# The bias of the compressed attention branch: added by TensorE into the accumulator instead of by VectorE into the probabilities

## The chip, the core and the metric

The kernel runs on one core of one Trainium2 chip. The metric is the time of one execution on the device in microseconds. The kernel before took 2542.52 us (median of 3 runs, 2541.4 to 2544.51). One of these executions was profiled; all durations below come from it. Matmul is TensorE (PE in the profile; its weight loads are listed apart as PEld), elementwise work is VectorE (DVE), activations are ScalarE (ACT), and GpSimd (POOL) does some elementwise work and issues the small transfers. SyncE (SP) issues the weight transfers.

## The reference, cut to what matters

The program is one step of a two-layer decoder trunk for 512 prompt tokens and 8 sample tokens: a pooling layer, a shared K/V projection, and one layer of sparse attention with three branches (compressed, selected, window). The change is in the compressed branch of the prompt tokens. There are 16 query heads in 4 groups, head size 128, and 31 compressed keys; compressed key n ends at position 16 n + 31.

```python
def compressed_branch(qg, qpos, kc, vc, rel_bias):
    end = jnp.arange(n_cmp, dtype=jnp.int32) * CMP_STRIDE + CMP_LEN - 1
    dist = qpos[:, None] - end[None, :]
    vis = dist >= 0
    bias = rel_bias[rel_bucket(dist)].transpose(2, 0, 1).reshape(N_KV, GROUP_REP, Tq, n_cmp)
    s = jnp.einsum('bqgrd,bngd->bgrqn', qg, kc).astype(jnp.float32) * SCALE + bias
    p = jax.nn.softmax(jnp.where(vis, s, NEG_INF), axis=-1)
    p = jnp.where(jnp.any(vis, axis=-1)[:, None], p, 0.0)
    o = jnp.einsum('bgrqn,bngd->bqgrd', p.astype(vc.dtype), vc)
    return o, p
```

## The kernel before

The dense products (input and output projections of both layers and the K/V projection) run in fp32 by a split: each weight tile is written as a rounded high part by ScalarE (`w_hi`, line 933) and a remainder by VectorE (`w_lo`, line 1278), the activations likewise (`h_hi`, `h_lo`), and TensorE adds three products of these parts, each over 260 of the 520 token columns (line 2003, function `quad`). A quad is one weight tile of 512 rows by 256 columns: 48 such matmuls.

The attention layer is a loop of 8 turns (`heads`), each for two query heads. A turn has 16 quads; after the fourth quad and every second one from there TensorE does the scores of one head and branch (`scores`, `u` from 0 to 5, `u < 2` the compressed branch), later the transposes of its probabilities (`turn`) and the product with the values (`values`). The engines run through written-out lists of steps and wait for each other by semaphores; there is no scheduler. VectorE does for each `u` the steps `softmax` and `factor` between two of its `w_lo` tiles, ScalarE the exponential, GpSimd the product with the row factor (line 877 for the compressed branch).

In the compressed branch of before, TensorE writes for each of the 4 tiles of 128 query rows the scores against the visible keys only: 7, 15, 23 and 31 of them (line 2140), side by side in the bank `work0` (`S[0]`). VectorE fills the 124 columns of `probs` with -1e30 (line 1639), adds bank and bias in four instructions (line 1642; the bias is read with a stride of 16 from `bias_heads`, the table that all branches use), takes the row maxima (line 1644) and subtracts them (line 1645).

The bias tables come from `g_scr`, in DRAM, which holds each head's bias by distance twice, falling and then rising (`GLEN` is 1025; a distance below zero holds -1e30). GpSimd copies it into `b_scr` in four transfers in the first output projection, each behind a wait for TensorE (line 804), and loads two heads of it per turn (line 864). The semaphore `hd_in` counts the four loads of a turn (two value groups, the bias, the compressed values), 16 each; TensorE and VectorE wait for it at `u == 0`.

Of the kernel before, what the change touches and what calls it, by code (L numbers as in the profile page):

```python
# [17 lines left out]
ALU = mybir.AluOpType  # L18
ACT = mybir.ActivationFunctionType
AX = mybir.AxisListType  # L20

P = 128
# [159 lines left out]
def build(nc, ins, outs):  # L182
# [4 lines left out]
    with ExitStack() as ctx:  # L187
# [141 lines left out]
        assert cursor[0] <= c_at  # L329
        cursor[0] = c_at + TS * P * 4  # L330
        QS = place("q_heads", [P, 2, TP])
        VCG = place("vc_group", [NCMP, P])
        GT = place("gate_rows", [P, NT, 48])
        assert cursor[0] <= c_norm_end, (cursor[0], c_norm_end)
# [70 lines left out]

        g_scr = dram("g_scr", (NH, 2 * GLEN))
        b_scr = dram("b_scr", (NH, P, 512))
        x_scr = dram("x_scr", (P, KT * T))
        vc_scr = dram("vc_scr", (NCMP, NKV * P))
        kcs_scr = dram("kcs_scr", (TS, P, NKV * NCMP))  # L410
# [292 lines left out]
        def _(pool):  # L703
# [88 lines left out]
            for c in range(4):  # L792
                pool.wait_ge(acc_free, 2 * (D_MIX + 2 * c + 2))
                pool.dma_start(flat(X[:, 4 * c:4 * c + 4, :]), x_scr[:, 4 * c * T:4 * (c + 1) * T]).then_inc(s_x1[c], 16)

            pool.dma_start(pool_s[0][:, 0:PB - 1, :], A["state_pool"][0][:, 1:PB, :]).then_inc(s_copy, 16)
            for g in range(NKV):

# [34 lines left out]
            pool.dma_start(KCS[:, :, :], kcs_scr.rearrange("b p n -> p b n")).then_inc(s_cin[0], 16)  # L833
            pool.wait_ge(h_ready, 3 * KT)
            pool.wait_ge(s_xs, 16)
            pool.wait_ge(s_bscr, 16 * (NH // 4))
            for s in range(4):

                pool.wait_ge(tm_out[s], 16 * len([n for n in range(25) if n % 4 == s]))
# [14 lines left out]
            def head_loads(i):  # L854

                wait(pool, c_done, 6 * i)
                g = i // 2
                gd = lambda w: w.rearrange("(t p) (g d) -> g p t d", p=P, d=P)
                for br, v in enumerate((kv_out_p[3], kv_out_p[5])):
                    src = gd(v)  # L860
                    src = src[bass.ds(g, 1)] if not isinstance(g, int) else src[g:g + 1]
                    pool.dma_start(VG[:, br, :, :], src.rearrange("o p t d -> (o p) t d")).then_inc(hd_in, 16)
                h2 = lambda w: (w[bass.ds(i * 2, 2)] if not isinstance(i, int) else w[2 * i:2 * i + 2]).rearrange("h p n -> p h n")
                pool.dma_start(BH[:, :, :], h2(b_scr)).then_inc(hd_in, 16)
                if isinstance(i, int) and i == 0:
                    pool.wait_ge(s_vcp, 16)
                vs = vc_scr.rearrange("n (g d) -> g n d", d=P)
                vs = vs[bass.ds(g, 1)] if not isinstance(g, int) else vs[g:g + 1]
                pool.dma_start(VCG[:, :], vs.rearrange("o n d -> (o n) d")).then_inc(hd_in, 16)
                if isinstance(i, int) and i == 0:  # L870
                    gates_out()

                for u in range(6):
                    n = 6 * i + u
                    pool.wait_ge(r_ready, n + 1)
                    if u < 2:
                        last = nc.gpsimd.tensor_tensor(  # L877
                            PR[:, 0:NT * NCMP].rearrange("p (t n) -> p t n", n=NCMP), PR[:, 0:NT * NCMP].rearrange("p (t n) -> p t n", n=NCMP),
                            STAT[:, 8:12].unsqueeze(2).broadcast_to([P, NT, NCMP]), ALU.mult)
                    else:  # L880
                        at = 0
                        for t in range(NT):
                            w = P * (t + 1)
                            last = nc.gpsimd.tensor_tensor(PR[:, at:at + w], PR[:, at:at + w],  # L884
                                                           STAT[:, 8 + t:9 + t].broadcast_to([P, w]), ALU.mult)
                            at += w
                    last.then_inc(p_ready, 1)
# [382 lines left out]
        def _(dve):  # L1270
# [357 lines left out]
            def softmax(i, u):  # L1628
                n, br, hh = 6 * i + u, u // 2, u % 2
                dve.wait_ge(a_done, n + 1)  # L1630
                if u == 0:
                    dve.wait_ge(hd_in, 64 * (i + 1))

                wait(dve, b_done, n)
                if u < 2:


                    pr = PR[:, 0:NT * NCMP].rearrange("p (t n) -> p t n", n=NCMP)
                    o(V.memset(PR[:, 0:NT * NCMP], NEG))
                    for t in range(NT):  # L1640
                        w, at = 8 * t + 7, (3 - t) * P + CL - 1
                        last = V.tensor_tensor(pr[:, t, 0:w], S[0][:, NCMP * t:NCMP * t + w], BH[:, hh, at:at + CS_ * (w - 1) + 1:CS_], ALU.add)
                    o(last)
                    o(V.tensor_reduce(STAT[:, 0:4], pr, AX.X, ALU.max))
                    V.tensor_tensor(pr, pr, STAT[:, 0:4].unsqueeze(2).broadcast_to([P, NT, NCMP]), ALU.subtract).then_inc(negm, 1)
                else:
                    where = (S[1][:, 384:512], S[2][:, 0:256], S[1][:, 0:384], S[0][:, :])

                    V.memset(STAT[:, 12:13], 0.0)
                    for t in range(NT):  # L1650
                        w = P * (t + 1)
                        at = W_AT[t] * P
                        last = V.tensor_tensor_reduce(PR[:, at:at + w], where[t], BH[:, hh, (3 - t) * P:512], 1.0, -3e38,  # L1653
                                                      ALU.add, ALU.max, STAT[:, t:t + 1])
                    o(last)
                    V.tensor_scalar(STAT[:, 0:4], STAT[:, 0:4], -1.0, None, ALU.mult).then_inc(negm, 1)  # L1656
# [192 lines left out]
        def _(pe):  # L1849
# [272 lines left out]
            def scores(i, u):  # L2122
                n, br, hh = 6 * i + u, u // 2, u % 2
                g = i // 2
                if br == 0:

                    pe.wait_ge(acc_free, 2 * (D_H + 4 * i) + hh + 1)
                if u == 0:

                    pe.wait_ge(hd_in, 64 * (i + 1))  # L2130

                wait(pe, pt_ready, n)
                wait(pe, pt2_ready, 4 * i + max(0, u - 2))
                qs = lambda t: QS[:, hh, P * t:P * t + P]
                if br == 0:
                    at = g * NCMP
                    kc = KCP[:, bass.ds(at, NCMP)] if not isinstance(at, int) else KCP[:, at:at + NCMP]
                    for t in range(NT):
                        w = 8 * t + 7
                        last = mm_(S[0][:, NCMP * t:NCMP * t + w], qs(t), kc[:, 0:w], start=True, stop=True)  # L2140
                else:
                    kt_ = KS if br == 1 else KW
                    kt_ = dyn(kt_, g)
                    where = (S[1][:, 384:512], S[2][:, 0:256], S[1][:, 0:384], S[0][:, :])
                    for t in (3, 2, 1, 0):
                        last = mm_(where[t], qs(t), kt_[:, :, 0:P * (t + 1)].rearrange("p o t -> p (o t)"), start=True, stop=True)  # L2146
                last.then_inc(a_done, 1)
# [179 lines left out]
```

## Time and profile before

| | |
|---|---|
| median of 3 runs | 2542.52 us |
| profiled execution, its own time | 2544.51 us |
| its span | 2542.6 us |
| TensorE matmul busy | 2454.8 us, 97% |
| TensorE weight load busy | 2281.5 us, 90% |
| VectorE busy | 909.5 us, 36% |
| ScalarE busy | 747.5 us, 29% |
| GpSimd busy | 372.8 us, 15% |
| granted TensorE clock, mean | 0.989 |

The span is the time from the first to the last instruction; the 1.9 us between it and the execution's time lie outside. Busy times of matmuls overlap one another, since they are pipelined: the time that one takes of the engine is the distance between the starts of two, not its own duration. One fp32 matmul of the source appears as two weight loads and two matmuls; a transpose appears as one of each. A form such as `31*128 31x512` is the stationary operand (31 partitions, 128 columns) and then the moving one.

### The profile page before, as it was taken

The page shows a single profiled execution, that of the slowest core. Times are in us where ns is not written, and L with a number is a line of the kernel's source. Part 1 is how long each engine was busy: PE and PEld are TensorE (multiplying, and loading weights), DVE is VectorE, ACT ScalarE, POOL GpSimd, SP SyncE. Part 2 cuts the span into 40 slices and gives each one's busy share as a digit, 9 for nine tenths or more (in the row PEclk, how much of TensorE's full clock was granted, in tenths as well). Part 3 has the DMA queues.
Part 4 walks back from the last instruction along what each step waited for, and adds up shares of the span by engine and source line. Part 5 has one row for each costly group of instructions (what it writes and reads, how often), then busy time and mean ns, then how long its engine had stood idle before and what let it go on. Part 6 is the DMA issues. An engine that isn't in the chain of part 4 may idle for free.

```text
span 2542.6 us, 49315 instructions
## 1 busy us (share of the span) xinstructions
PE 2454.8 (97%) x20784; PEld 2281.5 (90%) x20784; DVE 909.5 (36%) x1669; ACT 747.5 (29%) x1243; POOL 372.8 (15%) x501
## 2 busy tenths in 40 slices
PE   7998999999999999999999999999999999998996
PEld 6887888888999999999999999999998989867995
DVE  1235111221263353332634333333334343454334
ACT  1125121111232231111533333343424243432223
POOL 2002000691000000010312020101111111213000
PEclk9999999999999999999999999999999999999998
DMA  9985867676553445553532322323232323396221
GB/s 328 332 301 194 257 221 229 190 231 220 179 177 120 128 170 185 177 199 101 157 92 76 84 78 76 85 72 91 69 91 68 93 63 96 125 352 235 91 91 67
DMA packets 323999, 393.48 MB, mean 155 GB/s; under 512 B 21046, under 2 KB 287542, under 8 KB 321922
## 3 DMA queue, kind: packets, MB, share of 16 engines
q1 hardware_dynamic: 308738, 328.72, 40.6%
q0 software_dynamic: 15072, 61.92, 7.1%
q8 instruction: 157, 2.57, 0.4%
q14 instruction: 32, 0.26, 0.0%
HBM read 369.96 MB, written 42.69 MB: 162 GB/s over the span
## 4 chain that ended last, share of the span: by engine, by line
PE 90%; DVE 3%; DMA 2%; ACT 2%; issue 2%; SPq 1%; POOL 0%; DVEq 0%; ACTq 0%; POOLq 0%
PE acc L2003 69%; PE work L1924 4%; PE out_acc L2177 3%; PE work L1871 2%; PE work L2146 2%; PE work L2163 1%; PE work L2208 1%; PE acc L1871 1%; PE work L1912 1%; PE out_acc L2174 1%; DMA ada<-in_w_ada 1%; PE acc L2221 1%; DMA out<-token_rows 1%; ACT probs L1183 1%; PE work L2140 1%
## 5 line engine op out<-in xcount | busy, mean ns | idle before, releaser
L2003 PE MATMUL acc<-h_hi,w_hi 128*128 128x260 f32 x4896 | 1009.2, 287 | 20.1 <-DVE w_lo L1278 11.2
L2003 PE MATMUL acc<-h_hi,w_lo 128*128 128x260 f32 x4896 | 988.6, 284 | 0.0
L2003 PE MATMUL acc<-h_lo,w_hi 128*128 128x260 f32 x4896 | 987.4, 283 | 0.0
L2003 PEld LDWEIGHTS acc<-h_hi,w_hi 128*128 128x128 f32 x4896 | 756.2, 189 | 60.7 <-issue 55.4
L1278 DVE TENSOR_TENSOR w_lo<-raw,w_hi 128x1024 fp32r<-128x1024 f32 (+1 forms) x316 | 403.9, 1279 | 1045.6 <-ACT w_hi L933 1041.1
L2003 PEld LDWEIGHTS acc<-h_hi,w_lo 128*128 128x128 f32 x4896 | 757.5, 189 | 0.0
L2003 PEld LDWEIGHTS acc<-h_lo,w_hi 128*128 128x128 f32 x4896 | 756.6, 189 | 0.0
L933 ACT ACTIVATE w_hi<-raw 128x1024 fp32r<-128x1024 f32 (+1 forms) x316 | 332.7, 1053 | 1131.0 <-PE acc L2003 1122.1
L884 POOL TENSOR_TENSOR probs<-probs,row_stats 128x128 f32<-128x128 f32 (+3 forms) x128 | 110.2, 891 | 451.4 <-DVE row_stats L1667 451.4
L1924 PE MATMUL work<-rows_T_early,w_c_early 128*128 128x124 f32 x960 | 114.2, 278 | 0.7 <-ACT rows_T_early L977 0.7
L1924 PEld LDWEIGHTS work<-rows_T_early,w_c_early 128*128 128x128 f32 x960 | 111.7, 195 | 1.1 <-DVE rows_T_early L1351 1.1
L1183 ACT ACTIVATE probs<-probs,row_stats 128x128 f32<-128x128 f32 (+3 forms) x128 | 70.5, 552 | 70.0 <-DVE row_stats L1656 70.0
L2177 PE MATMUL out_acc<-probs_T,v_group 128*128 128x512 f32 (+3 forms) x256 | 76.0, 440 | 0.7 <-DVE o_times_z L1692 0.2
L1871 PE MATMUL work<-ada,c_cols 128*32 128x256 f32 x1024 | 70.0, 391 | 6.2 <-DMA ada<-in_w_ada 3.5
L2177 PEld LDWEIGHTS out_acc<-probs_T,v_group 128*128 128x128 f32 x256 | 46.1, 189 | 29.4 <-issue 18.4
L1679 DVE COPY probs_T<-work 128x512 f32<-128x512 f32 x32 | 22.1, 692 | 108.6 <-PE work L2163 108.6
L1219 ACT ACTIVATE z_silu<-acc 128x260 f32<-128x260 f32 x96 | 31.7, 382 | 80.8 <-PE acc L2003 80.8
L1653 DVE CUSTOM_DVE_ANT_0 probs<-work,bias_heads 128x128 f32<-128x128 f32 (+3 forms) x128 | 55.0, 486 | 0.0
L1912 PE MATMUL work<-consts,pages_early 128*128 128x128 f32 x256 | 35.7, 285 | 16.2 <-DMA pages_early<-in_cache_k_cmp 14.0
L1871 PEld LDWEIGHTS work<-ada,c_cols 128*32 128x32 f32 x1024 | 27.0, 110 | 26.7 <-DMA ada<-in_w_ada 4.0
L977 ACT ACTIVATE rows_T_early<-work 128x512 f32<-128x512 f32 x32 | 19.1, 596 | 105.5 <-PE work L1912 105.5
L877 POOL TENSOR_TENSOR probs<-probs,row_stats 128x124 f32<-128x124 f32 x16 | 6.2, 391 | 295.8 <-DVE row_stats L1671 295.8
(325 smaller groups left out, 1852.0 us busy)
## 6 DMA issues: line engine op xcount, KB each, us to landing
ada<-in_w_ada SPq DMA_DIRECT2D x192, 512.0 KB, 4.7
raw<-in_w_in_b SPq DMA_DIRECT2D x128, 512.0 KB, 3.9
raw<-in_w_in_a SPq DMA_DIRECT2D x64, 512.0 KB, 5.0
raw<-in_w_kv SPq DMA_DIRECT2D x48, 512.0 KB, 3.5
raw<-in_w_out_a SPq DMA_DIRECT2D x32, 512.0 KB, 3.5
raw<-in_w_out_b SPq DMA_DIRECT2D x32, 512.0 KB, 3.3
x_scr<-x POOLq DMA_DIRECT2D x2, 4160.0 KB, 14.3
pages_early<-in_cache_k_cmp SPq DMA_DIRECT2D x32, 256.0 KB, 4.2
```

Of the source, the lines that this page charges most:

```text
L884: last = nc.gpsimd.tensor_tensor(PR[:, at:at + w], PR[:, at:at + w], STAT[:, 8 + t:9 + t].broadcast_to([P, w]), ALU.mult)
L933: nc.scalar.activation(HI[j % 2][:, :, 0:n], RAW[j][:, :, 0:n], ACT.Copy).then_inc(hi_ready, 1)
L1183: last = nc.scalar.activation(PR[:, at:at + w], PR[:, at:at + w], ACT.Exp, bias=STAT[:, t:t + 1], accum_out=STAT[:, 4 + t:5 + t])
L1219: nc.scalar.activation(ZB[:, blk - 1, mm, half * HT:(half + 1) * HT], D[2 * mm + half][:, 0:HT], ACT.Silu)
L1278: V.tensor_tensor(LO[j % 2][:, :, 0:n], RAW[j][:, :, 0:n], HI[j % 2][:, :, 0:n].bitcast(F32), ALU.subtract).then_inc(lo_ready, 1)
L1653: last = V.tensor_tensor_reduce(PR[:, at:at + w], where[t], BH[:, hh, (3 - t) * P:512], 1.0, -3e38, ALU.add, ALU.max, STAT[:, t:t + 1])
L1871: last = mm_((D[2], D[3], S[2])[min(s, 2)][32 * g:32 * g + 32, 256 * half:256 * half + 256], CTF[:, k, :], ADA[b][:, g, :], start=(k == 0) ...
L1912: last = tr(S[g % 2][:, P * t:P * t + P], pg[:, t, P * g:P * g + P], ident)
L1924: last = mm_((S[2] if bank == 2 else D[3])[:, 0:NKV * NCMP], w1[kv][:, l, :], at, start=(l == 0), stop=(l == CL - 1))
L2003: last = mm_(out[half][0:n, 0:HT], part[slot][:, kk, cols_], src[:, k, half * HT:(half + 1) * HT], start=(first and part is HI and src is ...
L2146: last = mm_(where[t], qs(t), kt_[:, :, 0:P * (t + 1)].rearrange("p o t -> p (o t)"), start=True, stop=True)
L2177: last = mm_(O[:, P * j:512], VG[:, br - 1, j, :], PT[:, at:at + 512 - P * j], start=(j == 0), stop=(j == 3), skip_group_check=True)
```

## The change

The bias of the compressed branch gets a table of its own, keys on the partitions and queries along the row: `c_scr` in DRAM (16 heads, 31 keys, 512 queries), written by one more transfer from GpSimd, and `bias_cmp` (`BC`) on chip, loaded for two heads in each turn by a fifth load that `hd_in` counts. In `scores`, each of the four tiles now takes two matmuls into the same 31 columns: first `BC` as the stationary operand against the 31 by 31 identity, which writes the transposed bias, and then the queries against all 31 keys, added to it. VectorE's fill and its four additions go; the row maxima and the subtraction read the bank directly. `vc_group` and `gate_rows` move up by the size of `BC` on chip.

```diff
@@ buffers
         QS = place("q_heads", [P, 2, TP])
+        BC = place("bias_cmp", [NCMP, 2, TP])
         VCG = place("vc_group", [NCMP, P])
...
+        c_scr = dram("c_scr", (NH, NCMP, TP))
@@ GpSimd
+            pool.dma_start(c_scr, bass.AP(tensor=g_scr.tensor, offset=GLEN + 481, ap=[[2 * GLEN, NH], [-16, NCMP], [1, TP]])).then_inc(s_bscr, 16)
             pool.dma_start(pool_s[0][:, 0:PB - 1, :], A["state_pool"][0][:, 1:PB, :]).then_inc(s_copy, 16)
...
-            pool.wait_ge(s_bscr, 16 * (NH // 4))
+            pool.wait_ge(s_bscr, 16 * (1 + NH // 4))
...
                 pool.dma_start(BH[:, :, :], h2(b_scr)).then_inc(hd_in, 16)
+                pool.dma_start(BC[:, :, :], h2(c_scr)).then_inc(hd_in, 16)
@@ VectorE, softmax
                 if u == 0:
-                    dve.wait_ge(hd_in, 64 * (i + 1))
+                    dve.wait_ge(hd_in, 80 * (i + 1))
...
                 if u < 2:
+                    sc = S[0][:, 0:NT * NCMP].rearrange("p (t n) -> p t n", n=NCMP)
                     pr = PR[:, 0:NT * NCMP].rearrange("p (t n) -> p t n", n=NCMP)
-                    o(V.memset(PR[:, 0:NT * NCMP], NEG))
-                    for t in range(NT):
-                        w, at = 8 * t + 7, (3 - t) * P + CL - 1
-                        last = V.tensor_tensor(pr[:, t, 0:w], S[0][:, NCMP * t:NCMP * t + w], BH[:, hh, at:at + CS_ * (w - 1) + 1:CS_], ALU.add)
-                    o(last)
-                    o(V.tensor_reduce(STAT[:, 0:4], pr, AX.X, ALU.max))
-                    V.tensor_tensor(pr, pr, STAT[:, 0:4].unsqueeze(2).broadcast_to([P, NT, NCMP]), ALU.subtract).then_inc(negm, 1)
+                    o(V.tensor_reduce(STAT[:, 0:4], sc, AX.X, ALU.max))
+                    V.tensor_tensor(pr, sc, STAT[:, 0:4].unsqueeze(2).broadcast_to([P, NT, NCMP]), ALU.subtract).then_inc(negm, 1)
@@ TensorE, scores
-                    pe.wait_ge(hd_in, 64 * (i + 1))
+                    pe.wait_ge(hd_in, 80 * (i + 1))
...
                     for t in range(NT):
-                        w = 8 * t + 7
-                        last = mm_(S[0][:, NCMP * t:NCMP * t + w], qs(t), kc[:, 0:w], start=True, stop=True)
+                        out = S[0][:, NCMP * t:NCMP * t + NCMP]
+                        mm_(out, BC[:, hh, P * t:P * t + P], ident[0:NCMP, 0:NCMP], start=True, stop=False)
+                        last = mm_(out, qs(t), kc, start=False, stop=True)
```

On TensorE, the first call of `scores` for the compressed branch, between the fourth and the fifth quad of the first turn. Before (`kc_prompt_T` are the compressed keys, `q_heads` the queries):

```order
L2003 MATMUL acc<-h_hi,w_lo_56 128x260 x2
L2140 MATMUL work<-kc_prompt_T,q_heads 128x7
L2140 MATMUL work<-kc_prompt_T,q_heads 128x15
L2140 MATMUL work<-kc_prompt_T,q_heads 128x23
L2140 MATMUL work<-kc_prompt_T,q_heads 128x31
L2003 MATMUL acc<-h_hi,w_hi_53 128x260 x2
```

The same place in the changed kernel (lines are its own; line 2001 there is the line 2003 of before):

```order
L2001 MATMUL acc<-h_hi,w_lo_56 128x260 x2
L2138 MATMUL work<-consts,bias_cmp 128x31
L2139 MATMUL work<-kc_prompt_T,q_heads 128x31
L2138 MATMUL work<-consts,bias_cmp 128x31
L2139 MATMUL work<-kc_prompt_T,q_heads 128x31
L2138 MATMUL work<-consts,bias_cmp 128x31
L2139 MATMUL work<-kc_prompt_T,q_heads 128x31
L2138 MATMUL work<-consts,bias_cmp 128x31
L2139 MATMUL work<-kc_prompt_T,q_heads 128x31
L2001 MATMUL acc<-h_hi,w_hi_53 128x260 x2
```

Four matmuls have become eight, alternating between a stationary operand of 31 partitions (`bias_cmp`) and one of 128 (`q_heads`).

On VectorE, the first `softmax` and `factor` of the first turn, between two `w_lo` tiles. Before:

```order
L1278 TENSOR_TENSOR w_lo_56<-raw_50,w_hi_54 128x1024
L1639 MEMSET probs 128x124
L1642 TENSOR_TENSOR probs<-work,bias_heads 128x7
L1642 TENSOR_TENSOR probs<-work,bias_heads 128x15
L1642 TENSOR_TENSOR probs<-work,bias_heads 128x23
L1642 TENSOR_TENSOR probs<-work,bias_heads 128x31
L1644 TENSOR_REDUCE row_stats<-probs 128x4
L1645 TENSOR_TENSOR probs<-probs,row_stats 128x124
L1663 TENSOR_REDUCE row_stats<-probs 128x4
```

In the changed kernel:

```order
L1282 TENSOR_TENSOR w_lo_56<-raw_50,w_hi_54 128x1024
L1642 TENSOR_REDUCE row_stats<-work 128x4
L1643 TENSOR_TENSOR probs<-work,row_stats 128x124
L1661 TENSOR_REDUCE row_stats<-probs 128x4
L1662 RECIPROCAL row_stats<-row_stats 128x4
```

Five instructions have gone, and the two that follow read the bank `work` where they read `probs`.

## Rows read from the trace of the kernel before

**Rows 1.** The page: busy times, the granted clock by slice, and the chain.

```profile
PE 2454.8 (97%) x20784; PEld 2281.5 (90%) x20784; DVE 909.5 (36%) x1669; ACT 747.5 (29%) x1243; POOL 372.8 (15%) x501
...
PEclk9999999999999999999999999999999999999998
...
PE 90%; DVE 3%; DMA 2%; ACT 2%; issue 2%; SPq 1%; POOL 0%; DVEq 0%; ACTq 0%; POOLq 0%
```

**Rows 2.** Windows: stretch, busy (instructions) by engine, granted clock, DMA share, GB/s.

```profile
750.00:830.00 80.00, 80.00 (x668) 80.00 (x668) 26.97 (x43) 17.86 (x20) 2.20 (x2) 1.00 0.43 133
...
1400.00:2150.00 750.00, 744.86 (x5623) 691.56 (x5622) 278.99 (x640) 268.53 (x530) 104.97 (x133) 1.00 0.28 80
2150.00:2300.00 150.00, 145.27 (x1441) 119.37 (x1443) 68.42 (x162) 53.91 (x109) 32.72 (x47) 0.99 0.66 231
```

**Rows 3.** Instructions by form of TensorE, 1285 to 2150 us: busy us, mean ns, idle before.

```profile
L2003 PE MATMUL acc<-h_hi,w_hi 128*128 128x260 f32 x1846 | 382.5, 288 | 3.8 <-issue 3.8
...
L2140 PE MATMUL work<-kc_prompt_T,q_heads 128*128 128x31 f32 x4 | 0.8, 275 | 0.0
```

**Rows 4.** Instructions by form of VectorE, the same stretch.

```profile
L1642 DVE TENSOR_TENSOR probs<-work,bias_heads 128x31 f32<-128x31 f32 x15 | 2.9, 196 | 0.0
...
L1639 DVE MEMSET probs<- 128x124 f32 x15 | 2.4, 162 | 0.0
```

**Rows 5.** DMA issues of the page: KB each, median us from issue to landing.

```profile
raw<-in_w_out_a SPq DMA_DIRECT2D x32, 512.0 KB, 3.5
...
b_scr<-g_scr POOLq DMA_DIRECT2D x4, 1024.0 KB, 15.8
...
bias_heads<-b_scr POOLq DMA_DIRECT2D x8, 512.0 KB, 4.6
```

**Rows 6.** Timeline of GpSimd: the first copy into the old table, and the loads of the second turn.

```profile
790.43 1.11 POOL L804 DMA_DIRECT2D b_scr<-g_scr  x1 [41.89 <-PE acc L2003]
...
1392.09 0.54 POOL L869 DMA_DIRECT2D vc_group<-vc_scr  x1
```

**Rows 7.** Timeline of TensorE: the second turn's first call of line 2140.

```profile
1411.95 0.74 PE L2140 MATMUL work<-kc_prompt_T,q_heads 128*128 x6
```

**Rows 8.** Timeline of TensorE's two parts around one call of line 2140 (start us, us).

```profile
1292.36 0.29 PE L2003 MATMUL acc<-h_hi,w_lo 128*128 128x260 f32 x1
...
1292.37 0.98 PEld L2140 LDWEIGHTS work<-kc_prompt_T,q_heads 128*128 128x128 f32 x8
...
1293.27 0.19 PEld L2003 LDWEIGHTS acc<-h_hi,w_hi 128*128 128x128 f32 x1
...
1293.50 0.29 PE L2003 MATMUL acc<-h_hi,w_hi 128*128 128x260 f32 x1
```

**Rows 9.** Timeline around one call of line 2177, whose stationary operand has 128 partitions.

```profile
1343.18 0.28 PE L2003 MATMUL acc<-h_hi,w_lo 128*128 128x260 f32 x1
1343.29 0.19 PEld L2177 LDWEIGHTS out_acc<-probs_T,v_group 128*128 128x128 f32 x1
1343.82 0.59 PE L2177 MATMUL out_acc<-probs_T,v_group 128*128 128x512 f32 x1
1344.25 0.49 PE L2177 MATMUL out_acc<-probs_T,v_group 128*128 128x384 f32 x1
```

**Rows 10.** Timeline around one call of line 2174, whose stationary operand has 31 partitions.

```profile
1311.84 0.28 PE L2003 MATMUL acc<-h_hi,w_lo 128*128 128x260 f32 x1
1312.05 0.18 PEld L2174 LDWEIGHTS out_acc<-probs_T,vc_group 31*128 31x128 f32 x1
1312.16 0.18 PEld L2174 LDWEIGHTS out_acc<-probs_T,vc_group 31*128 31x128 f32 x1
1312.59 0.59 PE L2174 MATMUL out_acc<-probs_T,vc_group 31*128 31x512 f32 x1
1313.10 0.19 PEld L2003 LDWEIGHTS acc<-h_hi,w_hi 128*128 128x128 f32 x1 [0.76 <-issue]
```

**Rows 11.** Instructions by form of TensorE over the whole span.

```profile
L2227 PE MATMUL acc<-kc_sample_T,q_one_sample 128*32 128x31 f32 x64 | 2.0, 195 | 0.0
```

## The prediction

> **What bounds the kernel now.** I read the page first. TensorE is busy 2454.8 us, 97% of the span, the clock row shows nines, and 90% of the chain of work that ended last is TensorE's [rows 1]. Then the windows, since the change lies in one stage. The attention turns run from about 1290 to 2180 us. From 1400 to 2150 us TensorE is busy 744.86 of 750.00 us at a granted clock of 1.00, VectorE 278.99 us and GpSimd 104.97 us [rows 2]. So in that stage every piece of time added on TensorE is added to the span, and what leaves VectorE was covered by quads. From 1285 to 2150 us the largest idle time that the forms of TensorE show is 3.8 us, put down to issue and not to VectorE [rows 3]. The profiled execution took 2544.51 us, its span 2542.6, and the median of the three runs is 2542.52, 2 us below it. I work out a difference and put it on the median.
>
> **VectorE's share of the change.** Removed per call of the compressed branch are a fill of 162 ns and four additions, of which the widest takes 196 ns [rows 4]. That is at most 162 + 4 x 196 = 946 ns, and 15 us over the 16 calls. There are 16 calls, two heads in each of 8 turns. On the path this is worth 0: VectorE has 471 us free of the 750, and the quads of TensorE lie over it. The bounds are 0 and -5 us, as TensorE has only 750.00 - 744.86 = 5.1 us of idle time in the stage that anything could give back [rows 2]. The maxima and the subtraction now read the bank instead of on-chip memory. The trace has neither in that form; the additions that read the bank are the nearest row, and their 196 ns for 31 columns against 162 ns for the fill of 124 shows nothing that could grow past the cover. I take 0.
>
> **The transfers.** The copy into the new table has 496 pieces of 2 KB, the size of one of the four copies into the old table, which take 15.8 us to land [rows 5]. It is issued about 745 us, and before the first of those four, at 790.43 us, GpSimd waits 41.89 us for TensorE [rows 6], so about 1.1 us more of issuing is covered. The new traffic falls where TensorE is busy 80.00 of 80.00 us with the DMA engines at 0.43 [rows 2]. The weight tiles that TensorE needs there land in 3.5 us [rows 5]. Each is requested about three quads ahead, and a quad is 48 matmuls at a distance of 0.12 us (80.00 us over the 668 of the first window [rows 2]), 5.8 us, so the lead is 17 us. Even beside a copy of 15.8 us they are in time: the old copies of the same size run later in that same stretch and TensorE does not stop. I take 0, and as an upper bound one copy's 15.8 us exposed. In each turn the fifth load adds an issue of about 0.7 us on GpSimd, between the bias and the compressed values. In the second turn the last load is issued at 1392.09 us [rows 6] and TensorE first needs the set at 1411.95 us [rows 7]. The gap is 20 us, and a load four times as large as the new one lands in 4.6 us [rows 5]. The new wait adds 0. Queued behind it on TensorE would be the scores and the next quad, and what covers it is the first four quads of the turn.
>
> **TensorE's share: the loads.** This is the term that counts. In a call of before, the eight weight loads start at 1292.37 us and the next quad's load at 1293.27, so one takes 0.90 / 8 = 0.11 us, although the widest of the matmuls has only 31 columns [rows 8]. The matmuls themselves need far less: two instructions of line 2177 are 0.43 us apart for 512 columns [rows 9], which makes 0.026 us for 31. The call is therefore bound by its weight loads, and widening 7, 15 and 23 columns to 31 costs nothing. The call takes from the end of the last matmul of the quad (1292.36 + 0.12 = 1292.48) to the start of the next quad's first. The second of that quad starts at 1293.50, the first 0.12 earlier at 1293.38, so it is 0.90 us [rows 8]. The change adds four fp32 matmuls, hence eight loads. A load of 31 partitions is not shorter than one of 128: the two of line 2174 start at 1312.05 and 1312.16, again 0.11 us apart [rows 10]. Eight loads add 8 x 0.11 = 0.89 us to a call and 14.2 us to the kernel.
>
> **TensorE's share: the alternation.** Line 2174 is the only place in the turns where the stationary operand has 31 partitions, and it stands between quads of 128. The last matmul before it starts at 1311.84 and is through at 1311.96, but the first load starts at 1312.05: a gap of 0.09 us. On the other side its second matmul starts at 1312.59, is through 0.43 later at 1313.02, and the load of the next quad starts at 1313.10: 0.08 us, and that load was not done ahead either (the row says 0.76 us of idle time) [rows 10]. Line 2177 has 128 partitions and no such gap: the quad's last matmul is through at 1343.18 + 0.12 = 1343.30, and the load starts at 1343.29 [rows 9]. So going from one kind of stationary operand to the other costs about 0.085 us in which neither part of TensorE does anything, and the last short matmul cannot hide under a load. The Trainium skill (TensorEngine Tiling (Array Packing), Key Properties) says that changing the tiling mode, not just the tile, drains TensorE; by that rule, which these gaps bear out, each alternation here pays, and the rule speaks against a change that puts eight of them into each call.
>
> After the change each group is two loads, the tail of the second matmul, and the gap: 0.22 + 0.026 + 0.085 = 0.331 us. The call starts after the entering gap (1292.48 + 0.09 = 1292.57 on the clock of [rows 8]), has seven groups that end in a gap (2.32 us, to 1294.89), and then two loads and the load of the next quad (0.33 us, to 1295.22). That is 2.74 us for 0.90, or +1.84 us per call. Over 16 calls it is 29.4 us, of which 14.2 are loads and 15.2 the eight changes of kind per call.
>
> The trace has no alternation at this pace, so both ends are needed. From below: the gaps vanish when the matmuls are short, and 14.2 us stay. From above: each group waits for the whole recorded life of its last matmul, 0.275 us for 31 columns [rows 3], instead of 0.111. Then seven groups are 0.495 us, plus 0.17 us on entering and 0.33 at the end, 3.97 us in all; that is +3.07 per call and 49 us. I take the middle, as the gaps of [rows 10] are the nearest rows, and the same on both sides.
>
> **Sum.** 0 (VectorE) + 0 (transfers) + 14.2 + 15.2 = 29 us: 2544.5 + 29 = 2574 us for an execution like the profiled one, and 2542.5 + 29 = 2571.5 us on the median, 1.2% slower. Nothing behind the stage can take it back, since the window after it (2150 to 2300 us) starts with TensorE busy 145.27 of 150.00 us [rows 2] and its transfers are asked for by TensorE's own progress, so they shift with it.
>
> **Rivals.**
> - *Loads only.* The gap belongs to something else in line 2174, such as its wait for the transposed probabilities, and alternating costs only the loads: 2542.5 + 14 = 2557 us. For it: line 2174 is one place. Against it: the gap is on both sides, and the quad behind waits for the same kind of semaphore as the one behind line 2177.
> - *A longer drain.* Each change of kind waits for the end of the last matmul in full: 2542.5 + 49 = 2592 us. For it: the engine must be empty. Against it: the gap after 512 columns is only 0.08 us.
> - *The addition is hidden.* The new loads slip under the neighbours, as those of the quads do (two loads in 0.24 us beside two matmuls), and TensorE's other work pays nothing: 2542.5 us. For it: the new operand touches 31 partitions only. Against it: line 2140 shows its loads one behind the other with nothing over them [rows 8].
> - *Faster.* In each call the chain from scores to probabilities on VectorE is 0.9 us shorter. If the 5.1 us of idle time of TensorE in the stage came from that chain, and the added matmuls fit into the time in which TensorE waits for it, the kernel would take 2537 us. It decides where TensorE waits at the transposes of the compressed probabilities for GpSimd's product, and it needs the added work to stay under 0.3 us per call, what 5.1 us give over 16 calls. The rows show no such wait.
> - *The clock falls.* Short matmuls let the granted clock drop from 2.4 to 1.2 GHz behind each call. If it were at half over one quad behind each, that is 16 x 5.8 = 92 us more. Against it: the stage from 2150 to 2300 us, shows 0.99 [rows 2], although short matmuls such as the 64 of line 2227, of 31 columns each, lie in it [rows 11]. A partial fall is in the upper tail.
>
> **How the numbers follow.** My forecast (25 to 35 us added) has 0.55, loads only 0.20, the longer drain 0.11, the clock 0.03, hidden 0.06, faster 0.05. The predicted time is the likeliest, 2571 us. The range has to hold 8 in 10: the forecast, most of loads only (from 2556) and the nearer part of the longer drain (to 2586). About 0.2% (5 us) is what a measurement of this kernel can tell from no change. Slower than that: 0.55 + 0.20 + 0.11 + 0.03 = 0.89; within it 0.07, and faster 0.04.
>
> **What the changed profile would show.** Between the last matmul of the fourth quad and the first of the fifth there are 2.7 us instead of 0.90, with 16 loads; right if loads of `bias_cmp` and of `q_heads` come in pairs 0.11 us apart and pair to pair 0.33 us. If pair to pair is 0.22, loads only holds; at 0.5 the longer drain. TensorE's clock from 1400 to 2180 us stays at 1.00, VectorE's busy time falls by 11 to 15 us, and TensorE's instructions grow by 128 loads and 128 matmuls. The window from 750 to 830 us still shows TensorE full. The prediction is wrong if the turns end less than 10 us later, or if TensorE waits for `hd_in` or for weight tiles where it did not.

## The result and the profile after

The changed kernel takes 2586.81 us (median of 4 runs, 2580.05 to 2588.58) where the kernel before takes 2543.52. Over the recorded executions (the changed kernel has 26, from 2577 to 2589 us, with a median of 2584.5) the ratio is 1.0162, with a 95% interval of 1.0147 to 1.0175: slower by 37 to 45 us, 41 in the middle. The profiled execution took 2579.59 us with a span of 2577.8, 35 us over the one before.

The page of the changed kernel, the lines that answer to those of [rows 1]:

```profile
PE 2487.6 (96%) x20912; PEld 2307.1 (89%) x20912; DVE 898.6 (35%) x1589; ACT 747.2 (29%) x1243; POOL 382.0 (15%) x510
...
PEclk9999999999999999999999999999999999999998
...
PE 90%; DVE 3%; issue 2%; DMA 2%; SPq 2%; ACT 1%; POOL 0%; DVEq 0%; ACTq 0%; POOLq 0%
```

TensorE has 128 loads and 128 matmuls more and is still 90% of the chain. VectorE is 10.9 us less busy, GpSimd 9.2 us more.

Windows that hold the 16 calls of the compressed scores, from the start of the first into the last one (in the changed kernel the window ends 0.4 us before that call does), first before, then after:

```profile
1292.40:2149.20 856.80, 851.45 (x6419) 789.73 (x6417) 320.76 (x741) 308.33 (x611) 122.53 (x155) 1.00 0.29 80
```

```profile
1286.90:2181.80 894.90, 888.35 (x6543) 820.12 (x6542) 312.88 (x667) 308.84 (x611) 131.65 (x162) 0.99 0.28 78
```

The stretch is 38.1 us longer, 3 us more than the spans differ. The changed kernel reaches it 5.5 us earlier: up to there the trace's clock record has 17 us at the lower of its two levels, where that of the kernel before has 27, which by an estimate is worth 5 us, half of the difference. In the stretch the mean granted clock is 0.99 where it was 1.00.

The first call of the changed kernel on the timeline of weight loads:

```profile
1286.45 0.31 PEld L2001 LDWEIGHTS acc<-h_hi,w_lo 128*128 128x128 f32 x2
1286.91 0.29 PEld L2138 LDWEIGHTS work<-consts,bias_cmp 31*128 31x128 f32 x2
1287.24 0.30 PEld L2139 LDWEIGHTS work<-kc_prompt_T,q_heads 128*128 128x128 f32 x2
1287.58 0.29 PEld L2138 LDWEIGHTS work<-consts,bias_cmp 31*128 31x128 f32 x2
1287.91 0.30 PEld L2139 LDWEIGHTS work<-kc_prompt_T,q_heads 128*128 128x128 f32 x2
...
1289.26 0.30 PEld L2139 LDWEIGHTS work<-kc_prompt_T,q_heads 128*128 128x128 f32 x2
1289.47 0.30 PEld L2001 LDWEIGHTS acc<-h_hi,w_hi 128*128 128x128 f32 x2
```

And the matmuls at its two ends:

```profile
1286.70 0.29 PE L2001 MATMUL acc<-h_hi,w_lo 128*128 128x260 f32 x1
...
1289.82 0.28 PE L2001 MATMUL acc<-h_lo,w_hi 128*128 128x260 f32 x1
```

Pair to pair is 0.335 us, where [rows 8] had 0.22 for two loads. The last matmul of the quad is through at 1286.70 + 0.12 = 1286.82; the third of the next quad starts at 1289.82, so its first started at 1289.58. The call takes 2.76 us for 0.90, +1.86 us.

The clock around a later call (1534.4 to 1537.2 us) of the changed kernel, in windows with the granted clock third from the end:

```profile
1530.00:1534.00 4.00, 4.00 (x36) 4.00 (x35) 1.08 (x1) 0.73 (x3) 0.00 (x0) 1.00 0.38 102
1534.00:1537.40 3.40, 3.40 (x24) 2.97 (x23) 1.23 (x1) 2.77 (x5) 0.00 (x0) 1.00 0.10 34
1537.40:1541.00 3.60, 3.60 (x21) 3.60 (x21) 1.36 (x6) 0.48 (x2) 0.39 (x1) 0.57 0.51 146
```

Right behind the call the clock falls to its lower level, 1.2 GHz, and the next quad runs 21 matmuls in 3.6 us where 36 go into 4.0. What it costs is read from the two quads between this call and the next, from their first row to their last, before and then after:

```profile
1533.30 0.49 PE L2003 MATMUL acc<-h_hi,w_hi 128*128 128x260 f32 x2
...
1545.09 0.41 PE L2003 MATMUL acc<-h_hi,w_lo 128*128 128x260 f32 x2
```

```profile
1537.03 0.49 PE L2001 MATMUL acc<-h_hi,w_hi 128*128 128x260 f32 x2
...
1550.34 0.40 PE L2001 MATMUL acc<-h_hi,w_lo 128*128 128x260 f32 x2
```

That is 13.31 us where it was 11.79: 1.5 us for one fall of 3.4 us. The trace's clock record has five such falls in the stretch, all behind calls; the kernel before has none there. A sixth stands behind the sixteenth call, just outside the stretch:

```profile
2183.10:2186.40 3.30, 3.30 (x17) 3.30 (x17) 0.79 (x4) 0.28 (x1) 0.39 (x1) 0.50 0.58 159
```

Together: 16 x 1.86 - 0.4 = 29.4 us for the calls in the window, 5 x 1.5 = 7.5 for the falls, and 1.4 us for the idle time at the start of each loop turn that the trace puts down to issue (0.59 to 1.09 us a turn, together 5.2, where the kernel before has 3.8; a second record of the changed kernel has 4.7, so this term is partly scatter). That is 38.3 us beside the 38.1 measured.

### The profile page after: what moved, and what is told of

Read it like the earlier page. It is cut to its first block, busy times and chain, and to the rows that moved or that the text cites. A ratio compares the mean times of both kernels' runs of the same rounds, so it can differ in the third digit from the quotient of the medians.

```text
span 2577.8 us, 49490 instructions
## 1 busy us (share of the span) xinstructions
PE 2487.6 (96%) x20912; PEld 2307.1 (89%) x20912; DVE 898.6 (35%) x1589; ACT 747.2 (29%) x1243; POOL 382.0 (15%) x510
## 4 chain that ended last, share of the span: by engine, by line
PE 90%; DVE 3%; issue 2%; DMA 2%; SPq 2%; ACT 1%; POOL 0%; DVEq 0%; ACTq 0%; POOLq 0%
PE acc L2001 68%; PE work L1922 4%; PE out_acc L2176 3%; PE work L1869 2%; PE work L2145 2%; PE work L2162 1%; PE work L2207 1%; PE acc L1869 1%; PE work L1910 1%; PE work L2139 1%; PE work L2138 1%; PE out_acc L2173 1%; PE acc L2220 1%; DMA out<-token_rows 1%; DMA ada<-in_w_ada 1%
## 5 line engine op out<-in xcount | busy, mean ns | idle before, releaser
L1910 PE MATMUL work<-consts,pages_early 128*128 128x128 f32 x256 | 36.6, 290 | 17.0 <-DMA pages_early<-in_cache_k_cmp 12.7
L1910 PEld LDWEIGHTS work<-consts,pages_early 128*128 128x128 f32 x256 | 30.6, 149 | 22.7 <-issue 17.2
## 6 DMA issues: line engine op xcount, KB each, us to landing
x_scr<-x POOLq DMA_DIRECT2D x2, 4160.0 KB, 14.4
```

What stands on the lines that cost most here:

```text
L1910: last = tr(S[g % 2][:, P * t:P * t + P], pg[:, t, P * g:P * g + P], ident)
```

## The experiments

The edits are against the changed kernel, unless the text says otherwise; those that leave out matmuls (e3, e7, e9) leave out bias and mask, or scores, and serve for the time alone. Falls of the clock are counted in the stretch from first to last call. A call is measured as above, from the end of the quad before to the start of the next.

**e1: the bias padded to 128 partitions.** No change of kind is left; the number of matmuls stays.

```diff
-        BC = place("bias_cmp", [NCMP, 2, TP])
+        BC = place("bias_cmp", [P, 2, TP])
...
+            o(nc.gpsimd.memset(BC[:, :, :], 0.0))
...
-                        mm_(out, BC[:, hh, P * t:P * t + P], ident[0:NCMP, 0:NCMP], start=True, stop=False)
+                        mm_(out, BC[:, hh, P * t:P * t + P], ident[:, 0:NCMP], start=True, stop=False)
```

> The bias table is padded with zeros to 128 partitions, so that the added matmuls have a stationary operand of 128 partitions (against the first 31 columns of the 128 by 128 identity) like those of the queries; their number stays. Theory A (the prediction's, plus the falls of the clock seen in the profile after): per call 0.90 + 8 x 0.11 = 1.8 us, every load 0.11 us behind the one before, no gap; +14 us for the kernel, 2557 to 2559 us, and few or no falls of the clock in the turns. Rival B (a change of kind costs nothing; the loads and something else, such as accumulation into the same columns or the clock, make up the 2.76 us of a call): the call stays at 2.7 us and the time at 2580 to 2589 us.

Measured: 2561.91 us beside 2545.9 for the kernel before, ratio 1.0071 (1.0051 to 1.0090): 16 us more in the medians, where 14 were expected. Its weight loads on the timeline:

```profile
1290.32 0.31 PEld L2140 LDWEIGHTS work<-consts,bias_cmp 128*128 128x128 f32 x2
1290.55 0.30 PEld L2141 LDWEIGHTS work<-kc_prompt_T,q_heads 128*128 128x128 f32 x2
1290.78 0.30 PEld L2140 LDWEIGHTS work<-consts,bias_cmp 128*128 128x128 f32 x2
```

And the matmuls at its two ends:

```profile
1290.19 0.41 PE L2003 MATMUL acc<-h_hi,w_lo 128*128 128x260 f32 x2
...
1292.47 0.41 PE L2003 MATMUL acc<-h_lo,w_hi 128*128 128x260 f32 x2
```

Pair to pair is 0.22 us, the call 1.80 us (1290.43 to 1292.23). The number of loads, the order and the accumulation are those of the changed kernel, and a load takes 0.11 us in both; the call is 0.96 us shorter. That is the price of eight changes of kind, 0.12 us each. (The moving operand, the identity, goes from 31 to 128 partitions with the stationary one; the two are not told apart.) No falls of the clock. Rival B is out, and so is a wait between two matmuls on the same columns.

**e2: the four bias matmuls first, then the four of the queries.**

```diff
                     for t in range(NT):
-                        out = S[0][:, NCMP * t:NCMP * t + NCMP]
-                        mm_(out, BC[:, hh, P * t:P * t + P], ident[0:NCMP, 0:NCMP], start=True, stop=False)
-                        last = mm_(out, qs(t), kc, start=False, stop=True)
+                        mm_(S[0][:, NCMP * t:NCMP * t + NCMP], BC[:, hh, P * t:P * t + P], ident[0:NCMP, 0:NCMP], start=(t == 0), stop=False,
+                            skip_group_check=True)
+                    for t in range(NT):
+                        last = mm_(S[0][:, NCMP * t:NCMP * t + NCMP], qs(t), kc, start=False, stop=(t == NT - 1), skip_group_check=True)
```

> The four matmuls of the bias first, then the four of the queries: same matmuls, same operands of 31 and 128 partitions, but two changes of kind per call instead of eight. Theory A: 8 loads, tail and gap, 8 loads, and an entering gap: the call is 0.09 + 0.88 + 0.03 + 0.085 + 0.88 + 0.11 = 2.07 us for the 2.76 of after, so +1.17 us per call against before, +19 us, 2562 us without falls of the clock. Rival B (a change of kind costs nothing): 2.76 us, as after. Rival C (it is the alternation of two matmuls on the same 31 columns, each waiting for the result of the one before): also near 2 us here, but then e1, which keeps that order, stays at 2.7 us.

Measured: 2565.3 us, ratio 1.0081 (1.0060 to 1.0102), no falls.

```profile
1287.61 0.96 PEld L2137 LDWEIGHTS work<-consts,bias_cmp 31*128 31x128 f32 x8
1288.61 0.97 PEld L2140 LDWEIGHTS work<-kc_prompt_T,q_heads 128*128 128x128 f32 x8
1289.50 0.30 PEld L2001 LDWEIGHTS acc<-h_hi,w_hi 128*128 128x128 f32 x2
```

These are two blocks of eight loads: 1.00 us from the first to the second, which holds one gap, and 0.89 from the second to the quad, which holds none. The call is 2.11 us, 0.04 over the expectation. The order of the matmuls alone gives back half of the loss, the falls of the clock with it.

**e3: no bias matmuls at all.**

```diff
-                        mm_(out, BC[:, hh, P * t:P * t + P], ident[0:NCMP, 0:NCMP], start=True, stop=False)
-                        last = mm_(out, qs(t), kc, start=False, stop=True)
+                        last = mm_(out, qs(t), kc, start=True, stop=True)
```

> Leaves out the four added matmuls of each call, so the compressed branch has neither bias nor mask; all else of the change is there (new table, its copy and loads, five loads per turn, VectorE reading the bank, scores against all 31 keys). Theory A: call 0.90 us, time that of before within 2 us (2542 to 2546), VectorE busy 10 to 14 us less than before, no falls of the clock in the turns. Rival D (transfers or the wider matmuls cost something): 5 us or more over before.

Measured: 2545.03 us, ratio 0.9998 (0.9987 to 1.0009). The stretch of the calls and a call:

```profile
1290.60:2147.70 857.10, 851.28 (x6418) 789.81 (x6416) 310.67 (x666) 308.17 (x611) 131.66 (x162) 1.00 0.29 82
```

```profile
1290.60 0.98 PEld L2138 LDWEIGHTS work<-kc_prompt_T,q_heads 128*128 128x128 f32 x8
```

857.1 us for 856.8, with VectorE 10 us less busy. The new table, its copy, the fifth load, the wider matmuls and the relief of VectorE are worth nothing together; everything is in the added matmuls.

**e7: changes of kind without added loads.**

```diff
-                        mm_(out, BC[:, hh, P * t:P * t + P], ident[0:NCMP, 0:NCMP], start=True, stop=False)
-                        last = mm_(out, qs(t), kc, start=False, stop=True)
+                        if t % 2 == 0:
+                            last = mm_(out, BC[:, hh, P * t:P * t + P], ident[0:NCMP, 0:NCMP], start=True, stop=True)
+                        else:
+                            last = mm_(out, qs(t), kc, start=True, stop=True)
```

> Four matmuls per call as before, but the tiles 0 and 2 take the bias table (31 partitions) instead of the queries, the tiles 1 and 3 the queries without bias: eight loads as before, four changes of kind where there were none; it leaves out half of the scores. Theory A: 4 x 0.11 = 0.45 us per call more than before, 1.35 us instead of 0.90, +7 us for the kernel, 2551 to 2553 us, no falls of the clock. Rival B (a change of kind costs nothing): 2544 to 2546 us.

Measured: 2553.05 us beside 2543.4, ratio 1.0039 (1.0024 to 1.0053), no falls.

```profile
1288.48 0.29 PEld L2139 LDWEIGHTS work<-consts,bias_cmp 31*128 31x128 f32 x2
1288.81 0.30 PEld L2141 LDWEIGHTS work<-kc_prompt_T,q_heads 128*128 128x128 f32 x2
1289.15 0.29 PEld L2139 LDWEIGHTS work<-consts,bias_cmp 31*128 31x128 f32 x2
1289.48 0.30 PEld L2141 LDWEIGHTS work<-kc_prompt_T,q_heads 128*128 128x128 f32 x2
1289.70 0.30 PEld L2001 LDWEIGHTS acc<-h_hi,w_hi 128*128 128x128 f32 x2
```

Eight loads as before, but 0.33 us from pair to pair; only the last pair, followed by its own kind, is 0.22. The call is 1.43 us, 0.13 per change of kind. With nothing added at all, the alternation alone slows the kernel.

**e5: the kernel before, with the compressed values padded to 128 partitions.** This takes the only operand of 31 partitions out of the turns of before.

```diff
-        VCG = place("vc_group", [NCMP, P])
+        VCG = place("vc_group", [P, P])
...
+            o(nc.gpsimd.memset(VCG[:, :], 0.0))
...
-                pool.dma_start(VCG[:, :], vs.rearrange("o n d -> (o n) d")).then_inc(hd_in, 16)
+                pool.dma_start(VCG[0:NCMP, :], vs.rearrange("o n d -> (o n) d")).then_inc(hd_in, 16)
...
+            o(V.memset(PT[:, 0:512], 0.0))
...
-                    last = mm_(O[:, :], VCG[:, :], PT[0:NCMP, 0:512], start=True, stop=True)
+                    last = mm_(O[:, :], VCG[:, :], PT[:, 0:512], start=True, stop=True)
```

> The kernel before, with the compressed values padded by zeros to 128 partitions and the probabilities read over 128 partitions (rows 31 to 127 hold old finite numbers, zeroed once): line 2174 no longer changes kind. Theory A: its two gaps (0.09 and 0.08 us) go and the load behind it is done ahead again (0.11 us): 0.28 us per call, 16 calls, 4.5 us less than before, 2539 us; the stretch from the quad before it to the quad behind it is 0.97 us for 1.25. Rival E (the gaps of line 2174 come from its wait for the turned probabilities): no change, 2543.5 us, and the gaps stay.

Measured: 2538.33 us beside 2545.9, ratio 0.9977 (0.9967 to 0.9987): faster than both kernels. The place of [rows 10]:

```profile
1311.84 0.40 PE L2006 MATMUL acc<-h_hi,w_lo 128*128 128x260 f32 x2
1312.08 1.02 PE L2177 MATMUL out_acc<-probs_T,vc_group 128*128 128x512 f32 x2
1312.53 0.80 PE L2006 MATMUL acc<-h_hi,w_hi 128*128 128x260 f32 x2
1313.17 0.40 PE L2006 MATMUL acc<-h_lo,w_hi 128*128 128x260 f32 x2
```

The quad is through at 1312.08 and the matmul starts there; the next quad's third starts at 1313.17, so its first at 1312.93. That is 0.85 us, the bare 2 x 0.43 of its columns, where before it was 1.25. I had expected 0.97; the load on entering is hidden too. At the other calls the gain is 0.19 to 0.40 us; over all 16 it is 4.9 us. Rival E is out: the wait for the probabilities is still in the program, and the gaps are gone.

**e8: e1 and e5 together.**

> e1 and the padded values of e5 together: the bias is added by TensorE as in the change, and no matmul of the turns has a stationary operand of fewer than 128 partitions. Theory A: the effects add, 2562 - 6 = 2556 us, 13 to 14 us over before at the same chip, the price of the added loads alone; no falls of the clock in the turns.

Its edits are the two diffs above. Measured: 2554.85 us, ratio 1.0036 (1.0022 to 1.0050), no falls. The stretch of the calls is 866.5 us, 9.7 over before. The two effects add: 16 x 0.90 = 14.4 us for the loads less 4.9 for the values make 9.5.

**e6: e1 with each bias matmul issued twice**, to make a call as long as that of the changed kernel without any change of kind. The edit is against e1.

```diff
-                        mm_(out, BC[:, hh, P * t:P * t + P], ident[:, 0:NCMP], start=True, stop=False)
+                        mm_(out, BC[:, hh, P * t:P * t + P], ident[:, 0:NCMP], start=True, stop=True)
+                        mm_(out, BC[:, hh, P * t:P * t + P], ident[:, 0:NCMP], start=True, stop=False)
```

> The kernel of e1 (bias padded to 128 partitions) with each bias matmul issued twice in a row (the first is overwritten): 24 loads per call, no change of kind. Theory A for the calls: 24 x 0.11 = 2.7 us per call, as long as a call of after, and +0.9 us per call against e1, hence 2562 + 14 = 2576 us without falls of the clock. It tells two theories of the clock apart. Clock 1 (a call of 2.7 us with matmuls of 31 columns alone lets the granted clock fall): the turns show falls as after does, mean clock about 0.985, time up to 2586 us. Clock 2 (the falls need the gaps in which TensorE stands still at each change of kind): no falls in the turns, mean clock 0.989, 2576 us.

Measured: 2588.22 us, ratio 1.0174 (1.0157 to 1.0191), 12 us more than expected. The call is 2.69 us as expected. There are two falls of the clock, at most 3.4 us. The rest was in none of the theories:

```profile
1641.77 0.50 PE L2003 MATMUL acc<-h_hi,w_hi 128*128 128x260 f32 x2 [0.50 <-issue]
1645.06 0.40 PE L2003 MATMUL acc<-h_hi,w_hi 128*128 128x260 f32 x2 [1.59 <-issue]
```

At the start of each loop turn TensorE stops twice, once as it did before and a second time for 1.05 to 1.61 us, 8.8 us over six turns, put down to issue. The loop's body is longer by the added instructions; e4, with a body of the same length, shows the second stop too (0.94 to 1.48 us). Neither the changed kernel nor e1 has it.

**e4: the changed kernel with each bias matmul issued twice.** The edit is that of e6 on the operand of 31 partitions.

> The changed kernel with each bias matmul issued twice in a row (31 partitions both times, the first is overwritten): eight loads more per call than after, the same eight changes of kind. Theory A: 2.76 + 0.88 = 3.65 us per call, +14 us against after without regard to the clock, 2599 us; with calls this long falls of the clock at most calls (16 of 1.7 us against some 7), up to 2612 us. If a load of 31 partitions could not follow another at 0.11 us, the call would be above 4 us.

Measured: 2625.01 us, ratio 1.0321 (1.0304 to 1.0338).

```profile
1292.33 0.29 PEld L2138 LDWEIGHTS work<-consts,bias_cmp 31*128 31x128 f32 x2
1292.55 0.30 PEld L2139 LDWEIGHTS work<-consts,bias_cmp 31*128 31x128 f32 x2
1292.89 0.30 PEld L2140 LDWEIGHTS work<-kc_prompt_T,q_heads 128*128 128x128 f32 x2
1293.22 0.29 PEld L2138 LDWEIGHTS work<-consts,bias_cmp 31*128 31x128 f32 x2
```

```profile
1292.30:2222.60 930.30, 916.85 (x6668) 847.97 (x6667) 313.19 (x667) 308.77 (x611) 131.78 (x162) 0.97 0.27 75
```

Between the same kind 0.22, between kinds 0.33 to 0.34: a tile takes 0.89 us for 0.67. That part is as expected. The clock is at 0.97 over the stretch; its record has 11 falls, three of them twice as long, at most 24 us, and some begin inside a call. The expectation's upper end had 16 falls, 27 us, so the falls are not what made it 13 us too low. The second stops at the turns (7 us) and calls that are 2 us longer in all, since the clock falls inside some, make 9 of the 13; the first call also starts 5.4 us later than in the changed kernel.

**e10, e6 again, e9: where the clock falls.** The changed kernel and e6 were recorded once more, and e9 leaves the bias matmul of the last tile out.

```diff
-                        mm_(out, BC[:, hh, P * t:P * t + P], ident[0:NCMP, 0:NCMP], start=True, stop=False)
-                        last = mm_(out, qs(t), kc, start=False, stop=True)
+                        if t < 3:
+                            mm_(out, BC[:, hh, P * t:P * t + P], ident[0:NCMP, 0:NCMP], start=True, stop=False)
+                        last = mm_(out, qs(t), kc, start=(t == 3), stop=True)
```

> The changed kernel once more, for a second record of where the clock falls. If the falls come from the calls of 2.76 us, there are again several (3 to 8) in the turns, each right behind a call; if they were chance, none or one.

> The kernel with 24 loads per call and no change of kind, 2.69 us per call, once more. Its first record has two falls of the clock in the turns. If the length of the call alone decides, the number over both records is like that of after; if standing still counts too, it stays at a third of it or less.

> The changed kernel without the bias matmul of the last tile (that tile then has neither bias nor mask): 14 loads and six changes of kind, a call of 0.90 + 6 x 0.11 + 6 x 0.11 = 2.25 us. Theory A: +1.3 us per call against before, +21 us. On the clock: between e2 (2.06 us, no falls) and after (2.76 us, five in the turns); zero to two falls expected.

Measured in one execution each: 2581.95, 2587.5 and 2582.63 us beside 2547.05. The falls in the turns against all other records:

| kernel | call, us | changes of kind | falls between first and last call |
|---|---|---|---|
| before, e3, e5 | 0.90 | 0 | 0 |
| e7 | 1.43 | 4 | 0 |
| e1, e8 | 1.80 | 0 | 0 |
| e2 | 2.11 | 2 | 0 |
| e9 | 2.32 | 6 | 4 |
| e6, twice | 2.69 | 0 | 2 and 2 |
| after, twice | 2.76 | 8 | 5 and 5 |
| e4 | 3.65 | 8 | 11 |

I had expected zero to two falls for e9, and 2568 us. It has four, some 6 us, and two longer stops at the start of a turn (2.22 and 2.40 us), which make most of 3.5 us more idle time; with 1.42 us per call, 16 calls make 23 us, and the stretch is 31.7 us longer than before. The falls come at or behind long calls, and no kernel with calls of 2.11 us or less has one there, so they are an effect of the calls. A longer call without changes of kind has fewer than a shorter one with six, which suggests that the length does not decide alone. It is not shown: both records of the changed kernel have their five falls behind the same calls (5, 7, 10, 12 and 14), so a second record is hardly a new draw, and when the calls come may count as well. What decides stays open.

## Why the prediction was right, and where it was not

- **VectorE: 0 to the path.** Right. It is 10.9 us less busy, at the edge of the 11 to 15 us stated: the bound of 15 took the widest addition four times, and the maxima and the subtraction from the bank cost 287 and 286 ns where they were 282 and 287. The time did not move (e3).
- **The transfers: 0.** Right. The copy landed in 12.1 us, the weight tiles of that stretch in 3.8 us for 3.5 [rows 5], and TensorE is busy 80.00 of 80.00 us there as in [rows 2]. e3 holds them all and is at 0.9998.
- **The loads: +0.89 us per call.** Right: 0.90 by e1, 14.4 us.
- **The alternation: 0.331 us per group, call 2.74 us.** Right: 0.335 and 2.76 us. The two gaps at one call of line 2174 [rows 10], read against line 2177 [rows 9], do belong to the change of kind, as e5 shows; it gave back 0.40 us at that call, where I had expected 0.28 from those rows. The price per change is 0.12 us by e1 and 0.13 by e7, for 0.111 in the sum. The Trainium skill (TensorEngine Tiling (Array Packing), Key Properties) says that a change of the tiling mode, not just of the tile, drains TensorE. The trace agrees, if going from 128 partitions to 31 is such a change, which no view shows: each one costs 0.12 us here, and never the 0.275 us of a matmul's whole recorded life.
- **The clock: 0.** This step failed. The prediction had the fall as a rival of 0.03, priced at a full quad behind each call, and dismissed it because the stage from 2150 to 2300 us has a clock of 0.99 with short matmuls in it [rows 2, 11]. It falls behind six of 16 calls, for 1.5 us each: 9 us in the profiled execution. The comparison did not hold. A mean of 0.99 over 150 us does not say that the clock stayed up; in the kernel before it was at half inside that very stage, after a stop of TensorE of 3.14 us among short matmuls:

```profile
2236.27 4.07 PE L2208 MATMUL work<-consts,set_h 128*128 128x128 f32 x20 [3.14 <-DVE rows_T L1720]
```

```profile
2236.80:2240.20 3.40, 3.40 (x18) 3.18 (x15) 1.34 (x3) 1.19 (x2) 0.00 (x0) 0.50 1.00 363
```

Nor does that stage hold a run of 31-column matmuls as long as a call of the changed kernel: the 64 of line 2227 are busy for 2.0 us in all [rows 11]. So the sum had no term for the clock, and the rival's price, a quad at half speed behind every call (92 us), was ten times too high. A further 1.4 us are longer stops at the start of the loop turns.
- **The sum.** 29.4 us were forecast; in the profiled execution the calls give 29.8 (16 x 1.86) and the clock and the stops 10 more, 5 of which it gained back before the turns. The medians differ by 41 (2584.5 over 26 executions against 2543.5). The profiled execution is one of the faster, with a mean clock of 0.987 where the 26 have 0.985 in the middle; by an estimate that is 0.002 x 2580 = 5 us. The predicted 2571 us is 16 us under the median of the four runs, which lies 0.8 us over the upper end of the range, 2586. On the kernel before as it was first timed, 2542.52 us, the ratio of 1.0162 makes 2583.7 us: 12.7 over the forecast and just inside the range. That it reaches so far is luck: the range's upper end was set by the nearer part of a longer drain, while what led there was the clock. The executions of both kernels spread alike, the changed one from 2577 to 2589 us with mean clocks from 0.988 to 0.983, the kernel before from 2538.8 to 2549.8 us in 21, at 0.993 to 0.985.
- **Rivals.** "Loads only" is what e1 is, not the change. "A longer drain" would have shown 0.5 us per group. "Hidden" falls with 2.76 us per call. "Faster" falls with e3, which has VectorE's shorter chain and none of the added matmuls, and gains nothing.

## What to carry to other kernels

Work taken from an engine that is covered buys nothing, and the same work on the engine that sets the end costs its full price: ask where the cover is before moving it. A small matmul in fp32 costs its two weight loads (0.22 us here, for 7 to 31 columns alike). If its stationary operand has 31 partitions between neighbours of 128, add 0.12 us per change, or group such matmuls, or pad the operand with zeros to 128 partitions, which made the kernel before 0.23% faster. And count a long run of short matmuls as a risk for the clock of what stands behind it: calls of 2.3 us and more brought falls here, calls up to 2.11 us none.

## What the runs showed of the hardware that was not expected

- The granted clock fell to half at or behind calls of 2.3 to 3.65 us made of 31-column matmuls, although TensorE was busy throughout by the profile's count: 3.40 of 3.40 us in the window ahead of the fall. Behind the calls of 0.90 to 2.11 us in seven recorded kernels there was none. At a like length there were 2 falls without changes of kind (e6) and 5 with them (after), in the stretch of each of two records.
- A loop body longer by 16 loads and 16 matmuls per call (e4, e6) brought a second stop of TensorE at the start of each turn, 0.94 to 1.61 us, put down to issue; with eight of each (after, e1) there is one stop, as before. The length alone does not account for all: e9, with a shorter body than the changed kernel, has one stop per turn, but two of them last 2.22 and 2.40 us. What is behind it was not tried.
- A lone matmul of 31 partitions between quads costs more than its two gaps of 0.09 and 0.08 us: padding it to 128 gave 0.40 us at the first call and 0.19 to 0.40 at the others, as the loads on both sides are then done ahead as well.
